# A 128-byte gap behind `u` and one routing constant moved behind the expert buffers, in a hybrid RG-LRU / Conformer / mixture-of-experts layer

## What was changed

`desc`, a routing constant of 32 floats (128 bytes in each partition), is allocated last, behind the expert buffers, instead of ahead of `u`. All buffers between its old place and `u_lo` move down by 128 bytes. A gap of 128 bytes behind `u_lo` and another 128 bytes in the expert stage's `gap` give the 128 bytes back, so that everything behind them stays.

| start, bytes mod 1024 from the start of `ring` | before | after |
|---|---|---|
| weights of the mixer (`ring_r`), per chunk | 0 or 512 | 0 or 512 |
| `u_hi`, `u_lo` | 704 | 576 |
| `bufA_r`, `bufG_r`, `cpad_r`, `bufC_r`, `gateA_r` | 704 | 704 |
| `ring_high` (in the memory of `u`) | 704 | 576 |
| `ring_gain`, `hn`, `ring_out`, `xslot` | 704 | 704 |
| `extra` | 0 | 0 |

`selT`, `wslot`, `moments`, `rank`, `comb_hl` and `place_c` move down by 128 bytes as well. No instruction is added or taken away and no size changes.

```diff
-GAP = 40
+MIXER_GAP = 32
+GAP = 40 + MIXER_GAP
...
         iota_s = sb("iota_s", [P, SLOTS])
-        desc = sb("desc", [P, NE])
         slot_no = sb("slot_no", [P, 2])
...
         u_hi = sb("u_hi", [P, KC, T], F32R, mixer_mem)
         u_lo = sb("u_lo", [P, KC, T], F32R, mixer_mem)
+        sb("mixer_gap", [P, MIXER_GAP], F32, mixer_mem)
...
         rankT = sb("rankT", [NE, T], BF16, moe_mem)
+        desc = sb("desc", [P, NE])
         gfin = ring[:, GFIN_SLOT, 0:D]
```

## What the kernel has to compute

```python
def token_mixer(u, w_in, ...):
    z = u @ w_in
    u_rnn, u_gelu, c_val, c_gate, z_ga, z_gb = jnp.split(z, list(SPLITS), axis=-1)
    h = rg_lru(causal_depthwise_conv(u_rnn, rnn_conv_w, rnn_conv_b), ...)
    y_a = (h * jax.nn.gelu(u_gelu)) @ w_rnn_out
    c = causal_depthwise_conv(c_val * jax.nn.sigmoid(c_gate), conf_conv_w, conf_conv_b)
    y_b = jax.nn.silu(layer_norm(c, conf_ln_g, conf_ln_b)) @ w_conf_out
    return (jax.nn.sigmoid(z_ga) * y_a + jax.nn.sigmoid(z_gb) * y_b) @ w_out

def hierarchical_moe(u, ...):
    ...
    for e in range(N_EXPERTS):
        hid = jax.nn.silu(t @ w_gate[e]) * (t @ w_up[e])
        out = out + combine[:, e:e + 1] * (hid @ w_down[e])

def reference(x, ...):
    h = x + token_mixer(rms_norm(x, g_mix), ...)
    h = h + hierarchical_moe(rms_norm(h, g_ffn), ...)
    return rms_norm(h, g_final)
```

## The kernel as it stood

| | |
|---|---|
| median of 3 runs | 445.85 us |
| lowest and highest | 442.45 and 445.86 us |
| profiled execution | 442.92 us, span 440.1 us |
| mean granted TensorE clock | 0.984 |
| PE busy | 416.6 us (95%) |
| DVE busy | 236.5 us (54%) |
| DMA | 143.03 MB, mean 325 GB/s |
| chain of waits, shares | PE 51%, DVE 35%, DMA 4%, ACT 4% |

### Its profile

How to read it: one execution, slowest core, us unless ns; L and a number is a source line. 1 busy time by engine, 2 the same in 40 slices (tenths; PEclk the granted TensorE clock), 3 DMA queues, 4 the chain that set the end, 5 groups by cost and what they waited for, 6 DMA issues and landing times.

```text
span 440.1 us, 9389 instructions
## 1 busy us (share of the span) xinstructions
PE 416.6 (95%) x3722; PEld 341.2 (78%) x3722; DVE 236.5 (54%) x527; ACT 202.0 (46%) x344; POOL 156.4 (36%) x97
## 2 busy tenths in 40 slices
PE   8999999999999999999999899969789999999992
PEld 8899999998999999999987556634555575565751
DVE  2989999999999977985365121111102111211115
ACT  7774556849987499466152313210302033032123
POOL 4299998885999959007100000000000000000001
PEclk9999999999999999999999999998969999999998
DMA  8996888863676398979996999999999999999972
GB/s 294 295 288 221 293 292 290 294 239 97 149 233 201 113 373 287 333 243 363 407 375 234 420 418 421 418 414 417 421 421 418 422 414 421 422 419 420 413 288 97
DMA packets 58770, 143.03 MB, mean 325 GB/s; under 512 B 5044, under 2 KB 43964, under 8 KB 47976
## 3 DMA queue, kind: packets, MB, share of 16 engines
q1 hardware_dynamic: 58712, 142.44, 85.4%
q10 hardware_dynamic: 16, 0.00, 0.0%
HBM read 141.39 MB, written 1.05 MB: 324 GB/s over the span
## 4 chain that ended last, share of the span: by engine, by line
PE 51%; DVE 35%; DMA 4%; ACT 4%; SPq 2%; issue 2%; POOLq 0%; POOL 0%; ACTq 0%; DVEq 0%
DVE ps L1120 21%; PE ps L1767 14%; PE ps L1728 8%; PE ps L1827 6%; PE ps L1519 5%; PE ps L1520 5%; PE ps L1521 5%; DMA ring<-in_w_up 4%; PE ps L1700 3%; PE ps L1470 3%; DVE ps L1133 1%; ACT xslot L949 1%; SPq L537 1%; DVE cpad L1179 1%; DVE ps L1168 1%
## 5 line engine op out<-in xcount | busy, mean ns | idle before, releaser
L701 POOL TENSOR_TENSOR ring_r<-ring,ring_r 128x1024 fp32r<-128x1024 f32 x58 | 147.6, 2575 | 48.1 <-ACT ring_r L754 47.9
L1519 PE MATMUL ps<-u_hi,ring_r 128*128 128x256 f32 x368 | 102.2, 278 | 0.9 <-ACT bufC L842 0.5
L1520 PE MATMUL ps<-u_lo,ring_r 128*128 128x256 f32 x368 | 101.6, 276 | 0.0
L1521 PE MATMUL ps<-u_hi,ring_r 128*128 128x256 f32 x368 | 101.6, 276 | 0.0
L1120 DVE SCALAR_TENSOR_TENSOR ps<-cpad,par,ps 128x256 f32<-128x256 f32 x232 | 92.1, 482 | 1.1 <-ACT ps L787 1.1
L707 POOL TENSOR_TENSOR hres<-xslot,ring 128x512 f32<-128x512 f32 x1 | 1.3, 1269 | 223.7 <-ACT xslot L1008 223.7
L754 ACT ACTIVATE ring_r<-ring 128x2048 fp32r<-128x2048 f32 x34 | 65.3, 1920 | 11.3 <-DMA ring<-in_w_in 6.1
L1519 PEld LDWEIGHTS ps<-u_hi,ring_r 128*128 128x128 f32 x368 | 69.1, 188 | 1.7 <-ACT bufC L842 0.9
L1520 PEld LDWEIGHTS ps<-u_lo,ring_r 128*128 128x128 f32 x368 | 69.1, 188 | 0.0
L1521 PEld LDWEIGHTS ps<-u_hi,ring_r 128*128 128x128 f32 x368 | 69.1, 188 | 0.0
L1384 DVE SCALAR_TENSOR_TENSOR y_lo<-ps,wslot,y_hi 128x1024 fp32r<-128x1024 f32 x9 | 11.6, 1283 | 72.4 <-ACT y_hi L945 72.4
(11 more groups left out here) (285 smaller groups left out, 704.5 us busy)
## 6 DMA issues: line engine op xcount, KB each, us to landing
ring<-in_w_in SPq DMA_DIRECT2D x22, 1024.0 KB, 5.4
ring<-in_w_gate SPq DMA_DIRECT2D x16, 1024.0 KB, 12.3
ring_high<-in_w_gate SPq DMA_DIRECT2D x16, 1024.0 KB, 23.2
ring<-in_w_up SPq DMA_DIRECT2D x16, 1024.0 KB, 16.3
ring<-in_w_down SPq DMA_DIRECT2D x12, 1024.0 KB, 18.8
ring<-in_w_down SPq DMA_DIRECT2D x20, 512.0 KB, 13.1
extra<-in_w_up SPq DMA_DIRECT2D x8, 1024.0 KB, 25.7
ring<-in_w_rnn_out SPq DMA_DIRECT2D x4, 1024.0 KB, 5.0
```

Of the source, the lines that this page charges most:

```text
L701: gp.tensor_tensor(ring_r[:, MIX_SLOT + k % SEG, cols], ring[:, MIX_SLOT + k % SEG, cols], ring_r[:, HI_SLOT + k % SEG, cols].bitcast(F32) ...
L1519: pe.matmul(dst, w_hi(k), x_hi(k), start=(k == 0), stop=False)
L1520: pe.matmul(dst, w_hi(k), x_lo(k), start=False, stop=False)
L1521: last = pe.matmul(dst, w_lo(k), x_hi(k), start=False, stop=(k == KC - 1))
```

## Expected

The prediction took VectorE's chain of waits to bound the mixer, with TensorE waiting 0.6 us for it. Its terms, 0 us for `u`, the expert stage and the DMA, summed to 0 us: 445.0 us, range 441.0 to 448.8 us.

## Measured

Change in run time: +0.47%.

| | before | after |
|---|---|---|
| median of 20 runs | 445.98 us | 447.9 us |
| lowest to highest | 442.45 to 449.79 us | 444.38 to 450.55 us |
| ratio, 95% interval | | 1.0047 (1.0026 to 1.0068) |
| profiled execution, span | 442.92, 440.1 us | 447.85, 445.0 us |
| router's selection starts (end of the mixer) | 229.17 us | 233.44 us |

The kernel became slower by 0.47%. The time lies in the stated range and within 1%, but the interval leaves out 1: the change costs something, where the prediction had it at 0 us.

A forecast was written before the change was run, and what follows sets the result against it.

The forecast's parts named there:

- the stated range: Whole kernel: 441.0 to 448.8 us around a forecast of 445.0 us.
- within 1%: Whole kernel: the time stays within 1% of before, chance 0.72.
- what the move costs the `u` matmuls: Mixer, 1104 `u` matmuls on TensorE: the new address costs 0 us in the likeliest case.
- Its one row on sensitivity: Expert stage: `ring` at 0 and `ring_high` at 704 bytes take 380 and 379 ns, so no sensitivity to distance.
- the 6.6 ns between them: `u` matmuls: 113.3 against 106.7 ns; 6.6 ns each could be given back, 7.3 us over 1104, not reaching the end.
- The way to the other side: `u` matmuls: two TensorE reads collide, 8 ns more each, 8.8 us less 0.6 us slack, about 454 us; slower by over 1%: 0.15.
- VectorE's chain: End of the mixer: waits run over VectorE's taps, scan, `bufG_r` and centring, then ScalarE; TensorE waited 0.6 us for them.
- a faster `u` stage: Mixer: would only lengthen TensorE's wait for VectorE's chain and bring nothing at the end.
- a slower one: Mixer: a slower `u` stage would pass on all but 0.6 us of its loss.
- the move of `ring_high`: Expert stage: 0 us; a gain of over 1% (chance 0.13) would need it, or VectorE's chain shortening with TensorE's.

## Review

### Why the prediction was wrong, and where it was right

**The main cause.** At its new place `u` makes TensorE start most matmuls of the `u` panels every 117.8 ns instead of every 113.3 ns: 4.5 ns more on nearly all of 1104 matmuls, 4.9 us, of which 4.3 us arrived at the end of the mixer in the profiled execution (229.17 to 233.44 us). Three runs show it. With `u` at 576 bytes and the expert buffers back at their old place the ratio was 1.0101 (1.0051 to 1.0151); with the expert buffers moved and `u` back, 1.0001 (0.9961 to 1.0040); with `u` moved by 256 bytes, to the same place modulo 256, 1.0002 (0.9973 to 1.0032).

**Why only 0.47%.** The rate is not a constant of the address. In 88 stretches of the same matmuls, each begun after a stall, the operand at 704 bytes settled at 113.3 ns in 37 of 44 and at 117.8 ns in 7; at 576 bytes it was 8 and 36. An estimate from these counts: the odds of the slower rate rise from 16% to 82%, and 0.66 of the 4.3 us is 2.8 us on average; the 20 runs of each kernel gave 447.9 - 445.98 = 1.9 us, with an interval of 1.2 to 3.0 us. That the odds inside the layer are those of the stretches measured alone is assumed; there the outcome followed in part the moment at which a stretch began. The profiled execution of the kernel before was a lucky one: a second trace of the same kernel reached the end of the mixer at 231.08 us, because the panels behind `u` ran at 117.8 ns there, and against it the changed kernel lost only 2.4 us. So these two rates explain 1.9 us of the spread of one kernel's runs. A further 1.6 us between the same two traces arose behind the mixer, and its cause stays open.

**The step that failed.** The prediction put what the move costs the `u` matmuls at 0 us, without a row of these matmuls at another address. Its one row on sensitivity came from the expert stage, where `ring` at 0 and `ring_high` at 704 bytes beside the same operand took 380 and 379 ns; "I take 0 us here too", it said there. The runs showed 117.8 ns in place of 113.3 ns, 4.9 us at TensorE and 4.3 us at the end of the mixer. The row could not carry the `u` matmuls: they are of another form (float32r, with 128 columns of weights loaded for every 256 columns streamed, against float32 with 32), and a duration is a poor gauge of a pipelined stream. The `u` matmul's mean of 277 ns became 280 ns, 1%, while the distance from start to start rose by 4%. The margin stood in the prediction itself, which gave 106.7 ns for 256 columns at 2.4 GHz beside the measured 113.3 ns. It read the 6.6 ns between them as room to become faster, and not as a sign that something besides the columns limits the stream and could cost more. The Trainium skill, page "TensorE: Matmul & The Clock Gate", section "Back-to-back issue gap", says that in a stream of weight loads and matmuls both set the spacing. The matmuls run alone fit this as far as they go: they started every 113.3 to 120.0 ns, always above 106.7 ns. That the weight load is what holds them back no run here shows.

**The way to the other side saw the loss, with its size and its nature off.** The prediction's case for a slower kernel was that the new distance makes two reads of TensorE collide, at 8 ns more for each `u` matmul, and 454 us. Measured were 4.5 ns at this place. At 0 modulo 256 the size would have been nearly right: with `u` at 512 bytes every `u` matmul took 120.0 ns, 6.7 ns more, and the kernel 451.35 us, a ratio of 1.0156 (1.0111 to 1.0200). But it is not the distance between the two operands that fixes the rate. At a distance of 192 modulo 256 both rates were seen (113.3 ns with weights at 128 and the operand at 576 bytes, 117.8 ns at 384 and 576), and one pair of addresses takes either.

**How much of a slower `u` stage reaches the end was nearly right.** The prediction had VectorE's chain end last, with TensorE waiting 0.6 us for it, so that a faster `u` stage would bring nothing and a slower one would pass on all but 0.6 us. The second half held: VectorE ended its scan at 149.3 us, 0.3 us later than before, and then waited 3.92 us for ScalarE, which it had not done before. Of the 4.9 us at the matmuls 4.3 us arrived at the end of the mixer; with `u` at 512 bytes 6.0 us of 7.4 us had come through when TensorE was done with the square sums, so 1.4 us less and not 0.6 us. That a faster `u` stage would bring nothing was not tried: no address ran under 113.3 ns.

**No other engine is needed for the difference.** With no other engine at work, the operand at 704 and at 576 bytes gave the 113.3 and 117.8 ns of the full kernel. The Trainium skill, page "SBUF — State Buffer", section "SBUF: two separate sides", says that TensorE's reads never wait on another engine or on a DMA; these matmuls agree with it. Where inside TensorE or its reads the time goes stays open. That the weight load and the moving read meet is only argued, from the period of 256 bytes and from the pairs in which both operands were moved.

**The expert stage.** The prediction took 0 us for the move of `ring_high`, the expert weights that lie in the old memory of `u`, and nothing speaks against it: ratio 1.0001 (0.9961 to 1.0040) with it alone, which would still hide 0.4%. From the start of the selection to the end of the span the expert stage took 211.6 and 210.5 us with `ring_high` moved by 128 bytes, and 210.9, 212.8, 210.4 and 211.1 us in four traces with it at its old place.

### What to carry to other kernels

A full busy digit and a nearly unchanged mean duration don't say that a stream of matmuls is as fast as before: count the matmuls in a fixed stretch, or divide the time between two far starts. Where a stream of paired weight loads and matmuls is on the critical path, place the moving operand by measurement within 256 bytes, in a small probe with many restarts, as one stretch per address can mislead. A difference of half a per cent between two kernels may be a shift of odds: compare many runs, and look in each trace at which rate each stretch had settled.

### What the runs showed of the hardware that was not expected

- The interval between float32r matmuls with 128 weight columns and 256 moving columns depends on the operand's start modulo 256 bytes: with weights at 0 from 113.3 ns (192) to 120.0 ns (0 and 96), full granted clock, nothing else running.
- Two rates, 113.3 and 117.8 ns, exist for the same addresses. A stretch settles into one within some ten matmuls after a stall and then keeps it; in the kernel before it held from 24 to 99 us, over 600 matmuls. At 0 modulo 256, 18 of 18 stretches with the weights at 0 ran at 120.0 ns.
- Which of the two rates a stretch takes follows in part the moment at which it begins. With the wait ahead of it lengthened in 44 steps, six of the eight stretches at 576 bytes that ran at 113.3 ns lay exactly eight steps, 60 ns, apart.
- One unchanged kernel was seen with its later mixer panels at 113.3 ns in one trace and at 117.8 ns in another.
